# Spreading the projections that are inserted in an attention stream over all eight steps of a group

### What does this kernel compute?

```python
def reference(x, c, ...):
    x = x + 0.5 * g1 * swiglu(h1, ffn1_w1, ffn1_w3, ffn1_w2)
    x = x + g2 * token_mixing(h2, positions, w_in, ...)
    x = x + 0.5 * g3 * swiglu(h3, ffn2_w1, ffn2_w3, ffn2_w2)

def token_mixing(h, ...):            # h is 2048 x 1024
    z = h @ w_in
    qa, ka, va, qr, kr, vr, ret_gate, merge_a, merge_r = split(z)
    qa, ka = rope_half(rmsnorm(qa)), rope_half(rmsnorm(ka))
    oa = diff_attention(qa, ka, va, lam)        # 4 heads, two softmax maps each, 2048 keys
    qr, kr = retnet_rotate(qr), retnet_rotate(kr) / 8
    y = retention(qr, kr, vr, forward) + retention(qr, kr, vr, backward)   # chunks of 128
    y = rmsnorm(y) * silu(ret_gate)
    return (sigmoid(merge_a) * (oa @ w_branch_a) + sigmoid(merge_r) * (y @ w_branch_r)) @ w_out
```

### Which lines change?

In groups 0 to 15 the fill of each step is a part of a tile: `qk1` in steps 0 to 2 (4, 2 and 2 matmuls, bank 6), `v1` in steps 3 and 4 (4 and 4, bank 7), `rv` in steps 5 to 7 (3, 3 and 2, bank 7 too). Before, `rv` was whole in step 0, `qk1` in step 4 and `v1` in step 6. In groups 16 to 23 the first `rqk` tile is in steps 0 to 2 (bank 6), the second in steps 3 to 5 (bank 7), and `kv` in step 6 (bank 6); before, they were whole in steps 0, 2 and 1. The weights of `rqk` now take slot b, after the last `qk1` tile, and their load is issued in step 5 of group 15, after GpSimd's work on that tile; it was in step 1. The work that follows the tiles moves to other steps.

```diff
-             'v1': ('c', WSC), 'rqk': ('a', WSA)}
+             'v1': ('c', WSC), 'rqk': ('b', WSB)}
...
-        before = {'rv': 'rg', 'qk1': 'qk0', 'v1': 'v0', 'rqk': 'rv'}.get(load)
+        before = {'rv': 'rg', 'qk1': 'qk0', 'v1': 'v0', 'rqk': 'qk1'}.get(load)
...
-    def pe_tile(pe, load, n, b, cols):
+    def pe_tile(pe, load, n, b, cols, ks=(0, NCH)):
...
-        for k in range(NCH):
+        for k in range(*ks):
...
-        mm.then_inc(TZ.sem, TZ.up(key))
+        if ks[1] == NCH:
+            mm.then_inc(TZ.sem, TZ.up(key))
...
     def kv_bank(i):
-        return 7 if i < 7 else 6
+        return 6
...  pe_fill
         if P < 16:
-            if kp == 0:
-                pe_tile(pe, 'rv', P, 6, 512)
-            if kp == 4:
-                pe_tile(pe, 'qk1', P, 6, 512)
-            if kp == 6:
-                pe_tile(pe, 'v1', P, 7, 256)
+            if kp < 3:
+                pe_tile(pe, 'qk1', P, 6, 512, ((0, 4), (4, 6), (6, 8))[kp])
+            elif kp < 5:
+                pe_tile(pe, 'v1', P, 7, 256, ((0, 4), (4, 8))[kp - 3])
+            else:
+                pe_tile(pe, 'rv', P, 7, 512, ((0, 3), (3, 6), (6, 8))[kp - 5])
         elif P < 24:
-            if kp == 0:
-                pe_tile(pe, 'rqk', rqk_pair(p)[0], 6, 512)
-            if kp == 1 and P > 16:
+            if kp < 3:
+                pe_tile(pe, 'rqk', rqk_pair(p)[0], 6, 512, ((0, 4), (4, 6), (6, 8))[kp])
+            elif kp < 6:
+                pe_tile(pe, 'rqk', rqk_pair(p)[1], 7, 512, ((0, 3), (3, 6), (6, 8))[kp - 3])
+            elif kp == 6 and p:
                 pe_kv(pe, p - 1, kv_bank(p - 1))
-            if kp == 2:
-                pe_tile(pe, 'rqk', rqk_pair(p)[1], 6, 512)
...  act_fill
-        if kp == 0 and 1 <= P <= 16:
-            act_qk_rs(act, 1, P - 1)
         if P < 16:
-            if kp == 6:
+            if kp == 3:
                 act_qk_square(act, 1, P)
+            if kp == 5:
+                act_qk_rs(act, 1, P)
-        if P and kp == (3 if P < 24 else 5):
+        if P and kp == (2 if P < 24 else 5):
             act_epi(act, P - 1)
...  dve_fill
         if kp == 0 and P:
             dve_epi(dve, P - 1)
-            if 1 <= P <= 16:
-                v_copy(dve, 1, P - 1)
         if kp == 1 and 1 <= P < 24:
+            if P <= 16:
+                dve_rv(dve, P - 1)
             dve_epi_square(dve, P - 1)
-            if P <= 16:
-                dve_qk_norm(dve, 1, P - 1)
         if P < 16:
-            if kp == 1:
-                dve_rv(dve, P)
-            if kp == 4 and P:
-                dve_epi_out(dve, P - 1)
-            if kp == 6:
+            if kp == 3:
+                if P:
+                    dve_epi_out(dve, P - 1)
                 dve_qk_rope(dve, 1, P)
+            if kp == 5:
+                v_copy(dve, 1, P)
+                dve_qk_norm(dve, 1, P)
...  pool_fill
         if P < 16:
-            if kp == 6:
+            if kp == 4:
                 pool_qk_turn(pool, 1, P)
-            if kp == 1 and P == 15:
+            if kp == 5 and P == 15:
                 pool_win(pool, 'rqk')
```

More of the change, by code:

```diff
@@ L896, in pool_win_first @@
         pool_win(pool, 'v0')
-    def pe_tile(pe, load, n, b, cols):
+    def pe_tile(pe, load, n, b, cols, ks=(0, NCH)):
         slot, w = WSLOT[load]
-        if n == FIRST_TILE.get(load, 0):
-            pe.wait_ge(WAI[slot].sem, WAI[slot].at(load))
         key = (load, n)
-        before = BANK[b].take(key)
-        if before:
-            pe.wait_ge(BANK[b].sem, before)
+        if ks[0] == 0:
+            if n == 0:
+                pe.wait_ge(WAI[slot].sem, WAI[slot].at(load))
+            before = BANK[b].take(key)
+            if before:
+                pe.wait_ge(BANK[b].sem, before)
         g, t = n // 4, n % 4
-        for k in range(NCH):
+        for k in range(*ks):
             if load == 'rg' and t == 0:
@@ L911, in pe_tile @@
                            start=(k == 0), stop=(k == NCH - 1))
-        mm.then_inc(TZ.sem, TZ.up(key))
-    FIRST_TILE = {}
+        if ks[1] == NCH:
+            mm.then_inc(TZ.sem, TZ.up(key))
     def pe_rg(pe, n):
@@ L1028, in sp_turns @@
         for P in range(31):
-            if 1 <= P <= 16:
-                sp_qk_turned(sp, 1, P - 1)
-            if 16 <= P < 24:
-                sp_rqk_turned(sp, P - 16, 0)
             if P:
                 sp_attention_out(sp, P - 1)
-            if 16 <= P < 24:
-                sp_rqk_turned(sp, P - 16, 1)
+            if P < 16:
+                sp_qk_turned(sp, 1, P)
+            elif P < 24:
+                for s in range(2):
+                    sp_rqk_turned(sp, P - 16, s)
     def copy_to(eng, out, in_):
@@ L1052, in dve_rv @@
         dve.wait_ge(TZ.sem, TZ.at(('rv', n)))
-        dve.tensor_copy(out=RV[:, n, :], in_=ps(6)).then_inc(BANK[6].sem, 1)
+        dve.tensor_copy(out=RV[:, n, :], in_=ps(7)).then_inc(BANK[7].sem, 1)
     def rqk_pair(p):
@@ L1067, in dve_rqk_rope @@
             lambda ap: ap.rearrange("p (a h d) -> p a h d", a=8, h=2))
-        dve.tensor_tensor(out=by32(QA[s]), in0=by32(ps(6)), in1=TRC[:, n].unsqueeze(1).broadcast_to([128, 16, 32]),
+        dve.tensor_tensor(out=by32(QA[s]), in0=by32(ps(6 + s)), in1=TRC[:, n].unsqueeze(1).broadcast_to([128, 16, 32]),
                           op=ALU.mult).then_inc(QDA.sem, QDA.up(('r', p, s)))
-        dve.tensor_tensor(out=halves(QSQ[s]), in0=halves(ps(6))[:, :, ::-1, :],
+        dve.tensor_tensor(out=halves(QSQ[s]), in0=halves(ps(6 + s))[:, :, ::-1, :],
                           in1=TRS[:, n].unsqueeze(1).broadcast_to([128, 8, 2, 32]), op=ALU.mult).then_inc(
-            BANK[6].sem, 1)
+            BANK[6 + s].sem, 1)
     def pool_rqk_turn(pool, p, s):
         n = rqk_pair(p)[s]
-        pool.wait_ge(BANK[6].sem, BANK[6].at(('rqk', n)))
+        pool.wait_ge(BANK[6 + s].sem, BANK[6 + s].at(('rqk', n)))
         if p:
@@ L1224, in pe_kv @@
         if i == 0:
-            pe.wait_ge(BANK[6].sem, BANK[6].at(('rv', NT - 1)))
+            pe.wait_ge(BANK[7].sem, BANK[7].at(('rv', NT - 1)))
         before = BANK[b].take(('kv', i))
@@ L1467, in dve_fill @@
             dve_epi(dve, P - 1)
-            if 1 <= P <= 16:
-                v_copy(dve, 1, P - 1)
         if kp == 1 and 1 <= P < 24:
+            if P <= 16:
+                dve_rv(dve, P - 1)
             dve_epi_square(dve, P - 1)
-            if P <= 16:
-                dve_qk_norm(dve, 1, P - 1)
         if P < 16:
-            if kp == 1:
-                dve_rv(dve, P)
-            if kp == 4 and P:
-                dve_epi_out(dve, P - 1)
-            if kp == 6:
+            if kp == 3:
+                if P:
+                    dve_epi_out(dve, P - 1)
                 dve_qk_rope(dve, 1, P)
+            if kp == 5:
+                v_copy(dve, 1, P)
+                dve_qk_norm(dve, 1, P)
         elif P < 24:
-            if kp == 1:
-                dve_rqk_rope(dve, p, 0)
             if kp == 2 and P == 16:
@@ L1487, in dve_fill @@
                 dve.memset(RST, 0.0).then_inc(DCD.sem, DCD.up('state'))
-            if kp == 2 and P > 16:
+            if kp == 3:
+                dve_epi_out(dve, P - 1)
+                dve_rqk_rope(dve, p, 0)
+            if kp == 6:
+                dve_rqk_rope(dve, p, 1)
+            if kp == 7 and P > 16:
                 dve_state(dve, p - 1, kv_bank(p - 1))
[L1490 to L1493, removed]
         else:
@@ L1518, in pool_fill @@
         if P < 16:
-            if kp == 6:
+            if kp == 4:
                 pool_qk_turn(pool, 1, P)
-            if kp == 1 and P == 15:
+            if kp == 5 and P == 15:
                 pool_win(pool, 'rqk')
         elif P < 24:
-            if kp == 2:
+            if kp == 3:
                 pool_rqk_turn(pool, p, 0)
                 pool_kz(pool, p, 0)
-            if kp == 3 and P > 16:
-                pool_state(pool, p - 1, kv_bank(p - 1))
-            if kp == 4:
+            if kp == 6:
                 pool_rqk_turn(pool, p, 1)
                 pool_kz(pool, p, 1)
+            if kp == 7 and P > 16:
+                pool_state(pool, p - 1, kv_bank(p - 1))
         elif P < 32:
@@ L1535, in pool_fill @@
                     pool.wait_ge(TZ.sem, TZ.at(('rqk', 8)))
-                    pool.wait_ge(BANK[6].sem, BANK[6].at(('rqk', 8)))
+                    pool.wait_ge(BANK[7].sem, BANK[7].at(('rqk', 8)))
                 if P in (24, 26, 28, 30):
```

### Where does the old version spend its time?

The page is one execution under the profiler, slowest core; times in us unless marked ns, Lnnn a source line. Parts: engine busy times, 40 slices in busy tenths (PEclk is TensorE's granted clock), DMA queues, the critical chain, the costliest instruction groups (busy, mean ns, idle before and its releaser), DMA issues.

```text
span 1699.3 us, 27770 instructions; the slowest of 8 cores (1690.5 to 1699.3 us)
## 1 busy us (share of the span) xinstructions
PE 1585.7 (93%) x9676; PEld 774.0 (46%) x9676; DVE 755.4 (44%) x1458; ACT 626.9 (37%) x944; POOL 289.8 (17%) x358
## 2 busy tenths in 40 slices
PE   0599999799999998999998889999999999999999
PEld 0144444344444455555555554444444444444444
DVE  4744434444465484554555874455522212212111
ACT  3222211222233656777677863225222211211100
POOL 0500101000103150111245541011100101000100
PEclk9899999899999999999999999999999999999999
DMA  9976859766737131000212227347444436644533
GB/s 254 265 168 149 173 115 206 179 155 154 152 78 148 30 70 32 17 19 17 49 31 45 45 33 162 77 69 174 64 92 75 80 64 120 138 80 78 93 72 96
DMA packets 95863, 175.00 MB, mean 103 GB/s; under 512 B 41328, under 2 KB 45552, under 8 KB 95728
## 3 DMA queue, kind: packets, MB, share of 16 engines
q0 software_dynamic: 34416, 92.32, 32.9%
q1 hardware_dynamic: 60224, 78.80, 15.6%
q10 hardware_dynamic: 1088, 2.10, 0.5%
HBM read 240.46 MB, written 16.78 MB: 151 GB/s over the span
## 4 chain that ended last, share of the span: by engine, by line
PE 83%; DMA 6%; DVE 4%; issue 3%; ACT 2%; POOL 0%; SPq 0%; DVEq 0%; ACTq 0%; POOLq 0%
PE pp L609 17%; PE pp L605 17%; PE pp L631 15%; PE pp L910 10%; PE pp L1155 7%; PE pp L1610 5%; PE pp L1126 4%; DMA arena<-w_ada 3%; PE pp L1658 3%; ACT arena L1136 2%; DMA arena<-xT 2%; PE pp L1627 1%; PE pp L1636 1%; DVE arena L329 1%; DMA arena<-f1w 1%
## 5 line engine op out<-in xcount | busy, mean ns | idle before, releaser
L605 PE MATMUL pp<-arena 128*128 128x512 bf16 x1376 | 327.4, 381 | 12.9 <-DMA arena<-f1w 8.4
L609 PE MATMUL pp<-arena 128*128 128x512 bf16 x1376 | 326.8, 380 | 0.0
L631 PE MATMUL pp<-arena 128*128 128x512 bf16 x1408 | 308.6, 382 | 8.5 <-DVE arena L706 5.7
L694 DVE TENSOR_TENSOR arena<-arena,pp 128x512 bf16<-128x512 f32 x176 | 120.8, 688 | 399.1 <-PE pp L609 386.8
L654 ACT ACTIVATE arena<-pp 128x512 f32<-128x512 f32 x176 | 104.9, 597 | 461.1 <-PE pp L605 459.7
L1136 ACT ACTIVATE arena<-pp 128x1024 bf16<-128x1024 f32 x256 | 247.8, 1023 | 60.5 <-PE pp L1126 59.8
L631 PEld LDWEIGHTS pp<-arena 128*128 128x128 bf16 x1408 | 138.3, 98 | 179.7 <-issue 17.6
L605 PEld LDWEIGHTS pp<-arena 128*128 128x128 bf16 x1376 | 135.0, 98 | 177.7 <-issue 16.8
L609 PEld LDWEIGHTS pp<-arena 128*128 128x128 bf16 x1376 | 135.0, 98 | 163.5 <-issue 2.2
L910 PE MATMUL pp<-arena 128*128 128x512 bf16 (+1 forms) x896 | 182.1, 355 | 4.2 <-DMA arena<-w_qk 3.3
L1155 PE MATMUL pp<-arena 128*128 128x129 bf16 x2048 | 160.3, 221 | 8.6 <-DVE arena L1176 8.6
(11 more groups left out here) (152 smaller groups left out, 1249.4 us busy)
## 6 DMA issues: line engine op xcount, KB each, us to landing
arena<-w_ada SPq DMA_DIRECT2D x72, 512.0 KB, 9.4
arena<-f1w POOLq DMA_DIRECT2D x44, 512.0 KB, 10.2
arena<-f2w POOLq DMA_DIRECT2D x44, 512.0 KB, 7.1
x_kept<-arena SPq DMA_DIRECT2D x32, 256.0 KB, 6.6
arena<-x_kept SPq DMA_DIRECT2D x16, 512.0 KB, 5.5
outT<-arena SPq DMA_DIRECT2D x16, 512.0 KB, 5.5
arena<-xT SPq DMA_DIRECT2D x12, 512.0 KB, 20.3
arena<-f1w POOLq DMA_DIRECT2D x16, 384.0 KB, 15.0
```

The costliest lines, as they stand in the source:

```text
L605: mm = pe.matmul(ps(2 * q), lhsT=W1s[n][j % 3][:, k, fl * 128:(fl + 1) * 128], rhs=HTG[n][half][:, k, :], start=(k == 0), stop=(k == NCH - 1))
L609: mm = pe.matmul(ps(2 * q + 1), lhsT=W3s[n][j % 3][:, k, fl * 128:(fl + 1) * 128], rhs=HTG[n][half][:, k, :], start=(k == 0), stop=(k == N ...
L631: mm = pe.matmul(ps(4 + half), lhsT=W2s[n][j % 2][:, f, dl * 128:(dl + 1) * 128], rhs=GT[n][:, f, half * 512:(half + 1) * 512], start=(f = ...
L694: dve.tensor_tensor(out=GT[n][:, f, half * 512:(half + 1) * 512], in0=SL[n][q], in1=ps(up_bank(n, tg, m) + 1), op=ALU.mult).then_inc(GLU.s ...
```

### How fast was the old version?

| | us |
|---|---|
| time, median of three runs | 1702.8 |
| lowest and highest | 1701.22, 1702.96 |
| the profiled execution | 1701.03 |
| its span (core 6, the slowest) | 1699.3 |
| TensorE busy / ScalarE / VectorE / GpSimd in the span | 1585.7 / 626.9 / 755.4 / 289.8 |
| TensorE waited for the exponentials (L1126 for L1136) | 14.2, 26 times |
| TensorE waited for the evacuation (L1155 for L1176) | 8.6, 8 times |

### What was predicted before the run?

TensorE was taken to bound the attention stream. 1702.8 - 6.5 + 12.5 - 1.5 + 3 = 1710.3, taken a little lower, as exponentials further ahead may give back part of the wait: 1709 us, range 1701 to 1716.

### Faster or slower?

New time over old: 1.0152, so slower.

The changed kernel takes 1728.5 us, median of four runs (1726.0 to 1730.2), against 1702.8 us. The ratio is 1.0152 with a 95% interval of 1.0133 to 1.0172: 1.5% slower, some 26 us. The profiled execution took 1730.2 us and its slowest core, core 1, 1728.2 us. The spans of the cores have moved as one: their mean is 1693.9 us before and 1721.5 us after. In some executions of any of these kernels the cores of one die or of both show a lower granted clock and take longer; times and ratios here leave them out.

What follows compares the result with a forecast made beforehand.

Steps and rivals of the forecast that it cites:

- Spread fills take the wait for the exponential away, -6.5 us: First sixteen groups: TensorE's wait for ScalarE in steps without a fill goes, about 0.4 us in each of 16 groups.
- Four matmuls leave 0.55 us at the head, 23 times, +12.5 us: Head of a group: four matmuls end at 712.01, VectorE empties the banks at 712.52; TensorE waits some 0.55 us, 23 times.
- a gain of 1.5 us beside the head wait: Groups 16 to 23: little is there to be won, about -1.5 us.
- The rqk weights come late, once, +3 us: First rqk tile: load issued near 8.7 us into group 15, lands 6.6 us later, about 15.3; wanted at 12.3.
- the "once": Late weights were counted a single time, for the first rqk tile, at +3 us.

### Why was the prediction wrong?

The prediction was 1709 us, in a range of 1701 to 1716, slower with a chance of 0.64. The kernel took 1728.5. The direction was right; of 26 us I saw 6.

The main cause of the outcome is that the new order puts a half q/k tile at the head of each group, and three things there were not ready for it. The weights come late: TensorE waited 10.6 us for those of the second q/k tiles in group 0 (2.7 before) and, on the slowest core, 4.2 us for those of the rqk tiles in group 16, and those two groups grew by 6.8 and 5.3 us. The half fill no longer covers VectorE's evacuation, and in groups 16 to 23 GpSimd makes that evacuation later still: groups 1 to 15 grew by 7.5 us, 2.6 of them in group 3 for another reason (below), and groups 17 to 23 by 7.2. With a whole tile in step 0, both loads earlier and GpSimd out of the way, the kernel was 4 to 8 us over the kernel before and no longer 26.

Step by step:

- Spread fills take the wait for the exponential away, -6.5 us: right. The wait was 8.1 us in the first sixteen groups and is gone. But ScalarE was given other waits: its two small operations moved ahead to step 2, where they stand 1.58 us for VectorE, and step 3 takes 1.53 us where the same work takes 1.33, 0.2 us a group that the sum lacked.
- Four matmuls leave 0.55 us at the head, 23 times, +12.5 us: right in kind in the first stretch, where the profile shows 0.49 us in most groups (0.65 by the length of the step), and in two of the seven groups 17 to 23, 0.4 us. Cutting one tile of the kernel before in two made the same wait, 0.50 us in 13 groups, with nothing else changed. The two steps together gave a plain group 0.15 us more; it took 0.34 more, and 0.19 with only that one tile cut.
- The same step was too small for five of the seven groups 17 to 23, where the wait was 1.2 us in four and 1.56 in one. It took the evacuation's length as given by the kernel before. The change moves GpSimd's product on the second rqk tile from step 4 to just before the head, and while it runs a VectorE operation of 0.22 us takes 0.93. With the product moved off, that operation took 0.22 us in all seven groups; with it moved off VectorE's sums as well, a whole tile at the head and both loads earlier, the seven groups took 77.3 us, against 84.6 in the changed kernel and 81.2 with the whole tile alone. The prediction also gave groups 16 to 23 a gain of 1.5 us beside the head wait; the two groups that GpSimd left alone took 11.52 us instead of 11.02, the head wait and no gain.
- The rqk weights come late, once, +3 us: right in kind for these weights, wrong in the "once" (next point). The issue was at 8.6 us into group 15, where 8.7 was estimated, the wait 4.2 to 4.4 us on seven cores and 6.0 on one. With the load issued ahead of GpSimd's addition the wait was 0.6 us and group 16 took 11.2 us instead of 17.2. The load took longer than its 6.6 us, some 8.2 from issue to TensorE's first matmul, and the sum missed what follows an idle TensorE: four matmuls took 1.87 us instead of 1.04, and the granted clock stayed at 0.50 for 4.4 us. The term was 3 us; without the late issue group 16 was 6.0 us shorter.
- The step that failed outright is this "once": late weights in any other place were put at nothing. The prediction looked for them at the change of slot and not in the first group, though the kernel before already waited there, 3.3 us on its slowest core, for a tile in step 4. The change wants that tile in step 0, and the wait became 10.6 us in the mean of the cores. Group 0 grew by 6.8 us. With this load issued ahead of that of the value tiles, group 0 took 25.4 instead of 28.7 us.
- Also not in the sum: VectorE's decay work in group 3. The bank that `v1` and `rv` now share is not copied out in time, one wait of 1.9 us, and that group takes 14.5 us instead of 11.9. It took as long in every kernel with the new order, and that its cause is the shared bank comes from the trace alone and was not tried.

What stays open is how much of group 0's remaining 3.5 to 4 us is the load and how much the slow clock after the wait: on the slowest core of the kernel before, too, eight matmuls after the wait took 3.57 us instead of 1.90.

### What carries over to other kernels?

A wait that is hidden by work just behind it does not show in the profile of before. When work is taken from such a place, count what it covers there: here 1.73 us of matmuls stood over an evacuation of 1.52 us, and halving them exchanged a wait of 0.4 us for one of 0.5. When the order of work changes, go through the first and the last instance of each kind as well as the steady group, and ask of each weight when it can be issued, when it lands and when it is now wanted; the two groups with late weights made almost half of this loss. And look at which engines newly run side by side on the same memory at the head of the chain.

### What did the hardware show?

A VectorE operation on 128 x 2 elements took 0.93 us instead of 0.22 beside a GpSimd operation that reads SBUF, and one on 128 x 128 took 1.12 instead of 0.28; each ended, within 0.2 us, when GpSimd's did. Both read two operands from SBUF, and in both cases GpSimd's had begun 0.13 us earlier. The Trainium skill states this in "SBUF — State Buffer", section "Who interferes with whom": such an instruction contends with a GpSimd instruction that reads SBUF, and the later one blocks. The trace agrees with these numbers.

Parts of two to four matmuls instead of whole tiles cost TensorE nothing at the switches that can be measured: groups 17 to 23 took 77.3 us with the second tile in three parts and 77.4 with it whole. In a plain group of the changed kernel the steps with three, three and two matmuls of 512 columns took 1.53, 1.53 and 1.31 us. A step without a fill took 0.88 us in the kernel before, so the parts cost 1.73 us together, as a whole tile does.
